# Decode attention re-staged: compressed scores first, merge gates split four and twelve, one accumulator for the rows of eight sequences

### Which function is being tuned?

```python
proj = x @ w_in        # NSA q, k/v, gates | MoBA q, k/v | two merge gates g of 1024 channels each
# mixer A (NSA), per head, three softmaxes over keys: compressed blocks, selected blocks, window
p_c  = softmax(q.k_cmp + bias);  imp = p_c summed over the heads of a group
sel  = the best 16 blocks by imp (a sample has 17, its own among them, so one is dropped)
o_a  = g0 * (p_c @ v_cmp) + g1 * (softmax(q.k_sel) @ v_sel) + g2 * (softmax(q.k_win) @ v_win)
# mixer B (MoBA): blocks of 256 chosen by q . mean(k), top 3 past ones and the own one
o_b  = softmax(q.k) @ v
m = sigmoid(gA) * (o_a @ w_branch_a) + sigmoid(gB) * (o_b @ w_branch_b)
h = LN1(alpha * x + m @ w_out)
y = LN2(alpha * h + PEER(h))          # PEER: 128 experts of 16,384 per row, gathered by index
```

### Which lines change?

Nothing is computed differently, apart from the order of sums. Nine things change:

1. `decode_scores(15)` moves behind the transposes of the attention output.
2. The compressed scores go ahead of the window scores, into bank 4, and need no longer wait for `oT`. Both are computed in two strips of 32 rows side by side, one for sequences 0 to 3 and one for 4 to 7. `sd_mm` is raised ahead of the window scores; these have a semaphore of their own, `win_mm`.
3. The DVE adds bias to the compressed scores and takes their maximum ahead of `key_half(1)`, and normalises `pc` right behind it.
4. Four merge gates stand ahead of the value loop, 0 to 2 during the softmaxes and 3 behind the transposes of the weights; twelve stand in the loop, one or two behind each sequence (`MRG_BEHIND`). SP loads their weights in that order.
5. ACT copies no gate ahead of the first two exponentials, one ahead of each of the other two. Its sigmoid over the early gates takes one instruction instead of two.
6. The DVE normalises `pm` while ACT still does the window's exponential, and clears the four banks in two halves, one ahead of its copies of the weights and one behind `pnz`.
7. The three products of a sequence for its own token go. The DVE scales all eight sequences' new MoBA values at once (`new_m`), and five small products behind the first sequence's add the own tokens of all sequences.
8. `columns(b)` becomes `add_own(b)`: two products add a sequence's rows into row b (or 4b to 4b + 3) of accumulators in banks 2 and 3, shared by all sequences.
9. Behind the loop the DVE copies these accumulators out (`own_n`, `own_m`); five transposes behind the first pass of the branches and two DVE copies bring them into `oT`.

```diff
-        MRG_BANK = [(3, 4)[i % 2] if i < 8 else i % 2 for i in range(16)]
-        EXP_AFTER = (1, 2, 2, 2)
+        MRG_AHEAD = 4
+        MRG_BANK = [(3, 4, 3)[i] if i < 3 else i % 2 for i in range(16)]
+        EXP_AFTER = (0, 0, 1, 1)
+        MRG_BEHIND = [(4,), (5, 6), (7,), (8, 9), (10,), (11, 12), (13,), (14, 15)]
+        win_mm = sem("win_mm")
...
-            for n in range(W_MRG + PGRING, W_MRG + 8 + PGRING):
+            for n in range(W_MRG + PGRING, W_MRG + MRG_AHEAD + PGRING):
                 weight(n)
             for b in range(2, NB):
                 load_values(sp, (0, 2), b)
-                if W_MRG + 8 + PGRING + b - 2 < W_BRANCH:
-                    weight(W_MRG + 8 + PGRING + b - 2)
+                for i in MRG_BEHIND[b - 2]:
+                    if W_MRG + i + PGRING < W_BRANCH:
+                        weight(W_MRG + i + PGRING)
...
-            decode_scores(15)
...
             last.then_inc(oT_mm, 1)
-            pe.wait_ge(oT_v, 1)
-
-
+            decode_scores(15)
+
+
+            halves = [(b, b // 4 * STRIP) for b in (0, 4, 1, 5, 2, 6, 3, 7)]
+            for b, at in halves:
+                mm(ps[at:at + STRIP, 4, 0:NCMP_D], qbd_a[:, b, at:at + STRIP], kc_dk[:, b * NCMP_D:(b + 1) * NCMP_D], start=b % 4 == 0, stop=b % 4 == 3,
+                   tile_position=(0, at))
+            pe.wait_ge(ez_sb, 1)
...
+            mm(ps[0:ROWS, 4, 72:75], gz[:, :], cst[0:24, C_B24:C_B24 + 3], start=True, stop=True).then_inc(sd_mm, 1)
             pe.wait_ge(winpg_in, 32)
-            for b in range(NB):
-                mm(ps[0:ROWS, 6, :], qbd_a[:, b, :], win_k[:, b, :], start=(b == 0), stop=(b == NB - 1))
-            pe.wait_ge(oT_v, 1)
-            for b in range(NB):
-                last = mm(ps[0:ROWS, 0, 0:NCMP_D], qbd_a[:, b, :], kc_dk[:, b * NCMP_D:(b + 1) * NCMP_D], start=(b == 0), stop=(b == NB - 1))
...
+            for b, at in halves:
+                last = mm(ps[at:at + STRIP, 6, :], qbd_a[:, b, at:at + STRIP], win_k[:, b, :], start=b % 4 == 0, stop=b % 4 == 3, tile_position=(0, at))
+            last.then_inc(win_mm, 1)
...
-            for i in range(4):
-                merge_gate(i)
-
+            pe.wait_ge(oT_v, 1)
             pe.wait_ge(imp_rd, 1)
             mm(ps[0:ROWS, 2, 0:NCMP_D], cst[0:ROWS, C_GSUM:C_GSUM + ROWS], pc, start=True, stop=True).then_inc(imp_mm, 1)
-            for i in range(4, 8):
-                merge_gate(i)
+            merge_gate(0)
+
+            pe.wait_ge(dmax_sb, 1)
+            merge_gate(1)
+            merge_gate(2)
...
+            merge_gate(3)
+            pe.wait_ge(proj_sb, T_MRG + 2 + 3)
             pe.wait_ge(pdt_sb, 1)
             pe.wait_ge(pnz_sb, 1)
...
-            def columns(b):
+
+            def add_own(b):
 
                 pe.wait_ge(od_sb, b + 1)
-                mm(ps[:, 3, b * 8:b * 8 + 4], sel_n[:, b % 2, :], cst[:, C_JS:C_JS + 4], start=True, stop=True)
-                for j in range(NPAIR):
-                    last = mm(ps[:, 3, b * 8 + 4 + j:b * 8 + 5 + j], sel_m[:, b % 2, j * P:(j + 1) * P], cst[:, C_ONE:C_ONE + 1], start=True, stop=True)
-                last.then_inc(oc_mm, 1)
+                mm(ps[0:4 * NB, 2, 0:P], cst[:, C_ZJ + 28 - 4 * b:C_ZJ + 60 - 4 * b], sel_n[:, b % 2, :], start=b == 0, stop=b == NB - 1)
+                mm(ps[0:NB, 3, :], cst[:, C_ZE + 7 - b:C_ZE + 15 - b], sel_m[:, b % 2, :], start=b == 0, stop=b == NB - 1).then_inc(oc_mm, 1)
+                if b == 0:
+                    for at, t in ((0, T_VS), (2, T_VW)):
+                        for g in range(2):
+                            mm(ps[0:4 * NB, 2, g * HD:(g + 1) * HD], pnz[:, at + g, :], smp_n[:, t - KV0, g * HD:(g + 1) * HD], start=False, stop=False)
+                    mm(ps[0:NB, 3, :], ident[0:NB, 0:NB], new_m, start=False, stop=False)
...
-                mm(on, pnz[:, b, 8:16], smp_n[:, T_VS - KV0, :], start=False, stop=False)
-                mm(on, pnz[:, b, 16:24], smp_n[:, T_VW - KV0, :], start=False, stop=True)
-                new = smp_n[:, T_VB - KV0:T_VB - KV0 + 4, :].rearrange("p n c -> p (n c)")
-                mm(ps[strip[0], moba, :], pnz[:, b, 0:8], new, start=False, stop=True).then_inc(od_mm, 1)
+                mm(on, pTc[:, rb], vc_dn[:, b, :], start=False, stop=True).then_inc(od_mm, 1)
                 if b:
-                    columns(b - 1)
-                merge_gate(8 + b)
-            columns(NB - 1)
+                    add_own(b - 1)
+                for i in MRG_BEHIND[b]:
+                    merge_gate(i)
+            add_own(NB - 1)
...
+            pe.wait_ge(or_sb, 1)
+            tp(ps[:, 2, 256:256 + 4 * NB], own_n, ident[0:4 * NB, 0:4 * NB])
+            for j in range(NPAIR):
+                last = tp(ps[:, 2, 288 + j * NB:288 + (j + 1) * NB], own_m[:, j * P:(j + 1) * P], ident[0:NB, 0:NB])
+            last.then_inc(od_T, 1)
...
-            key_half(1)
...
             dve.wait_ge(sd_mm, 1)
...
+            own.loose(TT(pc, ps[0:R, 4, 0:NCMP_D], biasd[0:R, 0, 31:1024:16], ALU.add))
...
+            v.tensor_reduce(sm[:, 32:33], pc, AXX, ALU.max, negate=True).then_inc(dmax_sb, 1)
+            key_half(1)
...
-            v.memset(ps[:, 4:8, :], 0.0).then_inc(strips_zero, 1)
+            v.memset(ps[:, 6:8, :], 0.0).then_inc(strips_zero, 1)
```

More of the change, by code:

```diff
@@ L89 @@
 C_JS = C_MN + P
-C_M24 = C_JS + 4
+C_ZJ = C_JS
+C_ZE = C_ZJ + 60
+C_M24 = C_ZE + 15
 C_B24 = C_M24 + 8
@@ L246, in hybrid_layer @@
         gz = sb("gz", [24, ROWS])
-        pnz = sb("pnz", [NB, NB, 24])
+        pnz = sb("pnz", [NB, 4, 4 * NB])
         scores = feat_r[:, 0:4096]
@@ L436, in _ @@
                 weight(n)
-            sp.wait_ge(sd_mm, 1)
+            sp.wait_ge(win_mm, 1)
             load_out(0)
@@ L1062, in _ @@
                             pe.wait_ge(vp_in[b % 2][g // 2], 32 * (b // 2 + 1))
-                        mm(ps[strip[k], moba, :], pTm[:, g, rb], held[:, g, 0:512], start=first == 0, stop=first > 0 and k > 0, tile_position=(0, k * STRIP))
+                        mm(ps[strip[k], moba, :], pTm[:, g, rb], held[:, g, 0:512], start=first == 0, stop=first > 0, tile_position=(0, k * STRIP))
                     for k in range(STRIPS):
@@ L1427, in drop_one @@
                 own(TS(mask, cst[0:rows, C_IDX + 1:C_IDX + 1 + n], small[0:rows, 45:46], NEG, ALU.is_equal, ALU.mult))
-            own(TT(pc, ps[0:R, 0, 0:NCMP_D], biasd[0:R, 0, 31:1024:16], ALU.add))
-            v.tensor_reduce(sm[:, 32:33], pc, AXX, ALU.max, negate=True).then_inc(dmax_sb, 1)
+            dve.wait_ge(dexp_sb, 1)
+            own(v.reciprocal(sm[:, 40:41], sm[:, 36:37]))
+            own(TS(pc, pc, sm[:, 40:41], None, ALU.mult))
+            v.engine_nop().then_inc(imp_rd, 1)
             drop_one(P, small[:, 48:52], 4, small[:, 52:56], small[:, 56:60])
@@ L1475, in _ @@
             v.engine_nop().then_inc(pd_sb, 1)
+            dve.wait_ge(proj_sb, T_MRG + 2 + 2)
+            v.memset(ps[:, 4:6, :], 0.0).then_inc(strips_zero, 1)
             dve.wait_ge(pdt_mm, 1)
```

79 lines of the change are left out of this document (43 added, 36 removed).

### What did one profiled run look like?

The page is one execution under the profiler, slowest core; times in us unless marked ns, Lnnn a source line. Parts: engine busy times, 40 slices in busy tenths (PEclk is TensorE's granted clock), DMA queues, the critical chain, the costliest instruction groups (busy, mean ns, idle before and its releaser), DMA issues.

```text
span 1182.2 us, 14730 instructions
## 1 busy us (share of the span) xinstructions
PE 991.6 (84%) x4004; PEld 564.1 (48%) x4004; DVE 628.5 (53%) x1601; ACT 352.9 (30%) x1087; POOL 356.4 (30%) x417
## 2 busy tenths in 40 slices
PE   7998789898999997869999987777767876778774
PEld 6885465556567796325666632322222332233220
DVE  0001256434001357675675677688677668767556
ACT  1222134302000022435434333333342343434222
POOL 3310310010210002424443344444534443444440
PEclk9999899988788998989999999999989899998999
DMA  9865487863785657879999999999989999999994
GB/s 349 270 236 218 152 313 238 249 230 107 255 297 194 237 213 284 339 304 384 420 405 389 366 390 422 398 420 400 401 337 415 384 422 422 422 399 421 422 422 190
DMA packets 77062, 388.30 MB, mean 328 GB/s; under 512 B 11336, under 2 KB 14480, under 8 KB 42632
## 3 DMA queue, kind: packets, MB, share of 16 engines
q0 software_dynamic: 44000, 300.21, 63.4%
q1 hardware_dynamic: 28928, 82.65, 20.4%
q10 hardware_dynamic: 4080, 4.78, 1.2%
HBM read 384.52 MB, written 7.27 MB: 331 GB/s over the span
## 4 chain that ended last, share of the span: by engine, by line
PE 51%; DMA 17%; DVE 16%; issue 9%; ACT 4%; POOL 2%; SPq 1%; DVEq 0%; POOLq 0%; ACTq 0%
DMA big<-peer_uv,idx_r 16%; PE ps L1221 14%; PE ps L834 7%; DVE big L1680 6%; PE ps L1015 6%; PE ps L1119 4%; PE ps L1089 2%; PE ps L875 2%; POOL big L559 2%; PE ps L1063 1%; PE ps L965 1%; PE ps L1177 1%; PE ps L1104 1%; PE ps L967 1%; PE ps L912 1%
## 5 line engine op out<-in xcount | busy, mean ns | idle before, releaser
L1221 PE MATMUL ps<-big,kv_n 128*128 128x512 f32 x1024 | 493.7, 632 | 138.5 <-ACT kv_n L760 135.5
L559 POOL DMA_INDIRECT big<-peer_uv,idx_r x264 | 287.7, 1090 | 414.1 <-PE ps L1221 348.0
L1680 DVE CUSTOM_DVE_ANT_0 big<-big,x_n 128x1024 f32<-128x1024 f32 x256 | 308.4, 1225 | 171.8 <-DMA big<-peer_uv,idx_r 159.5
L1221 PEld LDWEIGHTS ps<-big,kv_n 128*128 128x128 f32 x1024 | 196.8, 200 | 416.8 <-issue 212.4
L750 ACT ACTIVATE gel<-dots 128x2 f32<-128x2 f32 x132 | 26.9, 204 | 353.3 <-DVE dots L1680 353.3
L760 ACT ACTIVATE kv_n<-cst,wts 128x128 f32<-128x128 f32 (+1 forms) x264 | 90.8, 391 | 4.3
L834 PE MATMUL ps<-xT_r,ring 128*128 128x264 f32 x368 | 84.7, 395 | 7.7 <-DMA ring<-wall 7.7
L834 PEld LDWEIGHTS ps<-xT_r,ring 128*128 128x128 f32 x368 | 71.7, 195 | 20.3 <-issue 7.7
L1015 PE MATMUL ps<-feat_r,ring 128*128 128x264 f32 x256 | 70.5, 441 | 0.0
L756 ACT ACTIVATE wts<-gk,gel 128x1 f32<-128x1 f32 (+1 forms) x256 | 61.4, 287 | 13.0
L1119 PE MATMUL ps<-xT_r,ring 128*128 128x136 f32 (+1 forms) x512 | 64.7, 280 | 0.0
(11 more groups left out here) (308 smaller groups left out, 999.0 us busy)
## 6 DMA issues: line engine op xcount, KB each, us to landing
ring<-wall SPq DMA_DIRECT2D x65, 512.0 KB, 5.0
ring<-pack_kv SPq DMA_DIRECT2D x80, 320.0 KB, 3.5
big<-pack_cmp POOLq DMA_DIRECT2D x42, 128.0 KB, 3.7
ring<-pack_kv POOLq DMA_DIRECT2D x16, 320.0 KB, 5.5
pg_r<-pack_kv SPq DMA_DIRECT2D x16, 320.0 KB, 5.4
pg_r<-pack_kv POOLq DMA_DIRECT2D x16, 320.0 KB, 5.8
big<-peer_uv,idx_r POOLq DMA_INDIRECT x264
big<-wall SPq DMA_DIRECT2D x2, 2048.0 KB, 12.4
```

The costliest lines, as they stand in the source:

```text
L559: pool.indirect_dma_start(uv_rows[:, slot, :], None, a["peer_uv"], off).then_inc(uv_in[slot], 16)
L1221: last = mm(ps[:, 4 + 2 * tt + c, :], diag[:, q, s, :], row, start=False, stop=stop)
L1680: v.tensor_tensor_reduce(out=uv_rows[:, slot, 0:D], in0=uv_rows[:, slot, 0:D], in1=hrow, scale=1.0, scalar=0.0, op0=ALU.mult, op1=ALU.add, ...
```

### What were the times without the change?

| | us |
|---|---|
| median of 3 runs | 1175.81 |
| lowest and highest | 1173.9 and 1182.0 |
| the profiled execution: its time | 1183.83 |
| the profiled execution: its span in the trace | 1182.2 |
| mean granted TensorE clock of that execution, as a share of full speed | 0.944 |

### Faster or slower?

Change in run time: -2.7%.

The changed kernel takes 1144.67 us, the median of four runs (1141.74 to 1148.66); the kernel before took 1176.18 beside it. The ratio is 0.9727, with an interval of 0.9677 to 0.9777: faster by 31.5 us. Five more runs in a later comparison gave a median of 1146.40, a ratio of 0.9725 (0.9702 to 0.9748). The profiled execution took 1147.09 us, its span is 1145.4 and its mean granted clock 0.950.

A forecast was written before the change was run, and what follows sets the result against it. PE was taken to bound the kernel, its loop at clock 0.83. Loop start 264.5 plus 76.4 and 3.0 ends at 343.9 against 381.3: 37 us off 1175.8 gives 1139; own bounds 1134 to 1146, range 1127 to 1157.

The forecast's parts named there:

- Up to `sd_mm`: Start of the stage, through transposes, chunk 15 and compressed scores: done at 239.8 us, bounds 238.5 to 242.4.
- the moment the stage was rebuilt from: The DVE finishing the last attention unit, at 234.1 us in the old trace, taken to stay where it is.
- The DVE's chain: From `sd_mm` to `pd_sb` the DVE sets the pace: its old stretches without waits sum to 16.9 us.
- Transposes 4.2 and gate 3 3.6: From `pd_sb` to the loop: transposes and small products 4.2 us, then gate 3 on PE 3.6; loop starts at 264.5.
- The loop at full clock: Value loop: pages 8 x 2.80, `add_own` 8 x 1.15, five products 1.5, twelve gates 43.3; 76.4 us in all.
- Half clock in the loop: Value loop: 3.0 us lost to half clock, a fifth of the old loss; bounds 0 and 15.6.
- Transfers: In the loop, two sequences' pages and weights need 356 GB/s against 376 when full; pages stay hidden, by 5%.
- Behind the loop: After the loop, five transposes fall into the 0.96 us in which PE waited for the DVE; nothing added.
- A: Rival, loop: clock stays 0.83 because it follows the page products; 22 us won, 1154 us; chance 0.13.
- B: Rival, loop: transfers become the bound, costing 5 us (1144) or 27 us (1166); chance 0.08.
- C: Rival, loop: clock falls and does not return; at 1.2 GHz throughout 1212 us, slower than before; chance 0.02.
- D: Rival, ahead of the loop: earlier scores bring nothing, the DVE held elsewhere; 9 us won, 1167 us; chance 0.05.

The follow-up runs named there:

- e4: Changed kernel with chunk 15, window scores and `key_half(1)` back in their old order ahead of the softmaxes, strips kept; 1149.9 us, ratio 0.974 to the kernel before.
- e1: Changed kernel with the own token's three products and the five column products back in every sequence; 1162.2 us, ratio 0.985 to the kernel before.
- e2: Changed kernel with only the own token's three products back in every sequence, shared accumulators kept; 1155.0 us, ratio 0.979 to the kernel before.
- e5: Changed kernel with the five column products back in every sequence and the own token's value products left out; 1150.7 us, a single run.
- e9: Kernel before with only the rows and own tokens of the change, on the old order and old gates; 1160.2 us, ratio 0.984 to the kernel before.
- e3: Changed kernel with eight gates ahead of the loop and one behind each sequence; 1145.4 us, ratio 0.971 to the kernel before.
- e8: Changed kernel with `pm`'s weights transposed as soon as scaled, ahead of the others, and their copies too; 1140.0 us, ratio 0.967 to the kernel before.
- e12: Changed kernel with the eight transposes of `pm` ahead of the eight of `psl` instead of by turns; 1139.9 us, ratio 0.967 to the kernel before.
- e7: Changed kernel with window and compressed scores again as products of 64 rows instead of two strips side by side; 1145.6 us, a single run.

### Why was the prediction right, and where its terms were off?

The forecast was 37 us less and 1139; measured are 37.1 us in the stage and 1144.67. The sign, the place and the mechanism held. That the sum came out within 0.3 us is luck in part: the loop started 2.0 us later than forecast and was 1.7 us shorter. By the runs the gain is 31.5 us, and 1144.67 lies at the upper end of the forecast's own bounds; these, added up again, reach 1144 and not 1146 (37.4 less 2.6 for the front and 3.0 for the clock). The sizes, in the order of the prediction:

- **Up to `sd_mm`**: forecast 239.8, that is 5.7 us behind the moment the stage was rebuilt from; the first compressed scores are on the DVE at +5.2 (238.60). The transposes (1.97) and chunk 15 ran at full clock (1.00 from 233.4 to 238.6), as argued. In e4's trace the order is worth 9.4 us at the loop's start.
- **The DVE's chain** of 16.9 took 16.3 (238.60 to 254.90). That old stretches can be added up once their waits are gone is the step that carried the front, and it was right within 0.6 us.
- **Transposes 4.2 and gate 3 3.6** were mis-sized: 5.6 and 5.3, since the clock fell during the transposes and came back only within gate 3. This is the largest error of the front, 3.1 us, and it is a cost the prediction took from rows at full clock alone. With the chain's 0.6 and the start's 0.5 the other way, the loop starts 32.4 us after the moment of reference instead of 30.4.
- **The loop at full clock**: 76.4 forecast, 77.7 measured. A sequence's pages are 2.80 as before (292.92 to 295.72), `add_own` 1.20 instead of 1.15, a gate about 3.7 instead of 3.61; twelve times 0.1 is nearly all of it.
- **Half clock in the loop**: 3.0 forecast, none measured. The reason given, that the own tokens' and column products bring the fall and not the pages, is what e1, e2, e5 and e9 show: the pages are the same in all four, and of these only e1, with both kinds of small products, has falls behind its first sequence. The rule cited there (the Trainium skill, "TensorE: Matmul & The Clock Gate", Part 1) came out right for the changed loop and wrong for e1 and the kernel before, whose loops have no gap either and a clock of 0.93 and 0.83.
- **Transfers** stayed hidden: PE waits for no page. I had set the pages' rate at 376 GB/s when full; 395 is what they reach over 11 us, so the margin was larger than the 5% given.
- **Behind the loop** nothing was added: the transposes L1113 and L1115 take 0.6 us and the wait at L1121 went from 0.96 to 0.56.

Of the rivals, A (clock as before) fell with 1.00, B (transfers) with e3's loop, shorter still and without a wait, C with the loop's clock, and D with scores that came 16 us earlier and a loop that started 28 us earlier.

**What stays open.** The stage is 37.1 us shorter, the medians differ by 31.5 and 31.0. The interval of the first comparison holds 37 and that of the second ends at 35. The profiled execution of the kernel before was 7.7 us above the median beside which it is set here, that of the changed kernel 2.4, and e9 against before shows the same 6 us. So the difference may lie in that one execution of before: its PEER is in the middle of the others', which would leave a loop that lost more to the clock than most. The 38 executions of the kernel before that stand beside the experiments with their clock bear this out in part: the slower ones tend to have the lower clock (0.937 at 1186 and 1187 us, 0.948 to 0.955 at 1173 to 1175.4), and the profiled one, at 0.944, would be in the lowest third. Where in the kernel the others lost it no trace shows.

Set against the changed kernel by the ratios to before, four kernels agree with their stages within 3 us: e1 14.8 us (stage 15.6), e9 13.8 (13.9), e3 -1.9 (0.6), e8 -6.7 (-5.3). Three do not: e2 6.9 (11.1), e12 -7.3 (-3.2) and most of all e4, 0.9 (9.4). A traced stage is one execution, and each ratio has an interval of 3 to 6 us either way, so only the larger differences are confirmed by the time.

Points 5 and 6 were not undone by themselves. Between e9, which has points 7 to 9 alone, and the changed kernel the stage differs by 13.9 us; order (9.4), strips (2.5) and split (0.6), undone one at a time, make 12.5 of it.

### What carries over to other kernels?

A chain that moves between engines can be rebuilt from the busy stretches of the old trace: take them without the waits and find what each hides. Here the sum held to 0.6 us where the clock stayed as it was in the old rows. When PE is busy throughout and yet slow, look at the granted clock by stretch and at which short products stand ahead of each fall, and price them twice, for what they last and for what the products behind them lose. A move that only shifts equal work from one side of a loop's start to the other, as the four gates, brought nothing that the runs could measure.

### What did the runs show of the hardware that was not expected?

- The clock falls with PE busy, and by combination: own tokens' products or column products alone left it at 1.00 over 75 to 87 us, both together gave 0.93 and, with fewer gates between them, 0.88 (and 0.85 in the kernel before, behind its first sequence).
- It fell in the transposes of the weights too, after 1.28 us of idle time (changed) or after none (e7), and in the changed kernel was back before gate 3 ended. In e3 the same transposes, after no idle time, left it at 1.00, and two executions of the changed kernel lost it 1.7 us apart.
- Transposes of 128 and 64 columns by turns cost 0.46 us a pair at full clock; eight of each kind in a row cost 1.04 and 0.71 in all, 0.22 a pair.
- A weight of 512 KB queued behind pages held PE up for 2.83 us in e3, although PE had 10.95 us of other gates ahead of it.
